# Routing tile by tile with the sample tile second, a direct table for the slots of the first four expert pairs, and expert loads held until the first gather

## The edit

The tiles are worked in the order 0, 4, 1, 2, 3, so that the sample tile is second and the last one has 128 rows. Each tile's experts are chosen as soon as its logits are there (`pick`), by fewer operations on one tile; ranks are accumulated on TensorE tile by tile (`ranks`), with chosen experts kept as two one-hot sets. For the first four pairs, a second and smaller table is accumulated tile by tile (`first_slots`, `first_tables`, `first_tokens`): a rank is compared with 0 to 63 directly and the comparison is the matmul's weights. The first four gathers read their indices from it. The general table (`all_slots`) and the stacked choice weights move on TensorE behind the gate/up of pair 0, and the operations on VectorE that read them behind `hidden` of pairs 0 to 2. After y, SyncE loads experts 3 and 4 only; 5, 6 and 7 wait for the first gather. The last tile's x1 store is issued by ScalarE.

The core of the diff:

```diff
+MARK = 1024
+QUICK = 4
+ORD = (0, 4, 1, 2, 3)
...
-    put("before", P, (p[:, None] < p[None, :]))
+    put("before", P, (p[:, None] < p[None, :]) - MARK * np.eye(P))
...
 # SyncE
-            for t in range(TT):
-                if t == TT - 1:
-                    sp.wait_ge(s_y, TT)
-                    for s in range(3, 8):
-                        load_parts(s, experts_d[s])
-                sp.wait_ge(s_x1, t + 1)
+            for i in range(TT - 1):
+                t = ORD[i]
+                sp.wait_ge(s_x1, i + 1)
                 rows = P if t < 4 else NS
                 sp.dma_start(x1_d[t * P:t * P + rows], x_tm[0:rows, t, :]).then_inc(s_x1s, 16)
+            sp.wait_ge(s_y, TT)
+            for s in range(3, 5):
+                load_parts(s, experts_d[s])
             sp.wait_ge(s_gx[0], 16)
-            sp.wait_ge(s_x1t, TT)
+            for s in range(5, 8):
+                load_parts(s, experts_d[s])
+            sp.wait_ge(s_x1t, TT + 1)
             sp.wait_ge(s_x1s, 16 * TT)
             load_parts(11, experts_d[11])
...
 # TensorE, in the loop over tiles of y (i = 1 to 4, t = ORD[i])
                     for k in range(KD):
+                        if i == TT - 1 and half == 1 and k == 4:
+                            router(3)
+                            ranks(2)
...
-                    if half == 0 and t > 1:
-                        router(t - 2)
+                    if half == 0:
+                        if i == TT - 1:
+                            m.then_inc(s_yh, 1)
+                        if i == 2:
+                            pe.wait_ge(s_cbu, 9)
+                            turn_x1(0)
+                        elif i == 3:
+                            router(1)
+                            turn_x1(2)
+                        elif i == 4:
+                            turn_x1(3)
+                            ranks(1)
                 m.then_inc(s_y, 1)
-                if t == 1:
-                    pe.wait_ge(s_cbu, 9)
-                turn_x1(t - 1)
-            router(TT - 2)
-            turn_x1(TT - 1)
-            router(TT - 1)
-            pe.wait_ge(s_cbu, 9)
-            stay_active(17)
...
-            mm(rank_of[:, 0], before, sel[:, 0], start=True, stop=True)
...
+                if i == 2:
+                    router(0)
+                    turn_x1(1)
+                elif i == 3:
+                    router(2)
+                    ranks(0)
+            ranks(3)
+            for i in range(3):
+                first_tables(i)
+            stay_active(8)
+            turn_x1(4, range(4))
+            turn_x1(4, range(4, KD))
+            first_tables(3)
+            router(4)
+            stay_active(8)
+            ranks(4)
+            first_tables(4, range(1), "first")
+            first_tables(4, range(1, QUICK))
             stay_active(15)
...
+            def ranks(i):
+                pe.wait_ge(s_msk, picked_by(("pick", i)))
...
+                for c in range(2):
+                    mm(rank_of[:, i], before, chosen[:, c, i], start=i == 0 and c == 0, stop=c == 1, skip_group_check=True)
+                for c in range(2):
+                    m = mm(rank_of[:, i + 1:TT + 1], ones, chosen[:, c, i:i + 1].to_broadcast([P, TT - i, NE]),
+                           start=False, stop=i == TT - 1 and c == 1, skip_group_check=True)
+                m.then_inc(s_pre, 1)
+
+            def first_tables(i, pairs=range(QUICK), step="slots"):
+                pe.wait_ge(s_msk, picked_by((step, i)))
+                for n in pairs:
+                    m = mm(first_table[:, 0, 0] if n == 0 else first_table[:, 1, n - 1],
+                           first_oh[i % 3][:, n].rearrange("p e r -> p (e r)"), token[:, i],
+                           start=i == 0 and n < 2, stop=i == TT - 1, skip_group_check=True)
+                m.then_inc(s_pre, 1)
...
 # TensorE, in the loop over pairs
-            pe.wait_ge(s_idx, 1)
             turn_tokens(0, 0, 16)
             for n in range(PAIRS):
...
                 gate_up(pair_slots(n), u, ...)
+                if n == 0:
+                    choice_weights()
+                    all_slots()
                 turn_tokens(n + 1, (n + 1) % 4, 16 * ((n + 1) // 4 + 1))
+                if n == 1:
+                    pe.wait_ge(s_row, 1)
...
 # GpSimd
             pool.wait_ge(s_x1s, 16 * TT)
-            pool.wait_ge(s_idx, 1)
...
+                if n < QUICK:
+                    pool.wait_ge(s_qi, 1 if n == 0 else 2)
+                elif n == QUICK:
+                    pool.wait_ge(s_idx, 1)
-                gather(xg[n % 4], idx_i[:, n:n + 1], s_gx[n % 4])
+                gather(xg[n % 4], (idx_q if n < QUICK else idx_i)[:, n:n + 1], s_gx[n % 4])
...
 # VectorE
+            def pick(i):
...
+                tt_(lg, ps[0:r, 6, i * 36:(i + 1) * 36], br[0:r], ALU.add).then_inc(s_msk, 1)
...
+                L(tr_(gm, gl, AX, ALU.max))
+                L(v.scalar_tensor_tensor(gk, gl, gm, C("ramp", r)[:, 0:NG], ALU.is_ge, ALU.add))
+                L(tr_(gt, gk, AX, ALU.max))
+                L(ts_(pn, gk, gt, -BIG, ALU.is_lt, ALU.mult))
+                L(tt_(e.rearrange("p (g e) -> p g e", g=NG), el.rearrange("p (g e) -> p g e", g=NG),
+                      pn.unsqueeze(2).to_broadcast([r, NG, EPG]), ALU.add))
+                L(v.max(top, e))
+                L(v.scalar_tensor_tensor(key, e, top[:, 0:1], C("ramp", r), ALU.is_ge, ALU.add))
+                L(v.scalar_tensor_tensor(key, e, top[:, 1:2], key, ALU.is_ge, ALU.add))
+                L(v.max(k8, key))
+                tt_(chosen[0:r, :, i], key.unsqueeze(1).to_broadcast([r, 2, NE]),
+                    k8[:, 0:2].unsqueeze(2).to_broadcast([r, 2, NE]), ALU.is_equal).then_inc(s_msk, 1)
+
+            def first_slots(i, n0=0, n1=QUICK):
...
+                v.scalar_tensor_tensor(first_oh[i % 3][:].rearrange("p n e r -> p (n e) r")[:, e],
+                                       rank_of[:, i, e].unsqueeze(2).to_broadcast(shape), float(MARK),
+                                       C("iota")[:, 0:CAP].unsqueeze(1).to_broadcast(shape), ALU.add, ALU.is_equal
+                                       ).then_inc(s_msk, 1)
+
+            def first_tokens(n0, n1, step):
...
+                v.scalar_tensor_tensor(idx_q[:, n0:n1], held, float(EMPTY), C("lim")[:, 0:n1 - n0],
+                                       ALU.add, ALU.min).then_inc(s_qi, 1)
...
+            for i in range(3):
+                norm_tile(i)
...
+            pick(0)
+            pick(1)
+            norm_tile(3)
+            pick(2)
+            dve.wait_ge(s_yh, 1)
+            L(y_rows(4, 0))
+            half_stats(4, 0)
+            for i in range(3):
+                first_slots(i)
+            pick(3)
+            dve.wait_ge(s_y, TT)
+            L(y_rows(4, 1))
+            L(half_stats(4, 1))
+            row_moments(4)
...
+            L(normed(4, 0, 1))
+            inverse_std(4, P)
+            shifted(4, 0, 1)
+            L(normed(4, 1, 2))
+            shifted(4, 1, 2)
+            first_slots(3)
+            pick(4)
+            first_slots(4, 0, 1)
+            first_tokens(0, 1, "first")
...
+            first_slots(4, 1, QUICK)
+            first_tokens(1, QUICK, "table")
```

More of the change, by code:

```diff
@@ L120, in constants @@
     put("fold2", P, p[:, None] % CAP == np.arange(CAP)[None, :])
-    put("i4", P, np.tile(np.arange(NG), (P, 1)))
-    put("i8", P, np.tile(np.arange(EPG), (P, 1)))
+    put("ramp", P, np.tile(-np.arange(NE) / 64.0, (P, 1)))
     put("e64", P, np.tile(CAP * np.arange(NE), (P, 1)))
-    tok = p[:, None] + P * np.arange(TT)[None, :]
-    put("tokid", P, np.stack([np.where(tok < T, tok + c_ * T - EMPTY, 0) for c_ in range(2)], 1))
-    put("valid", P, tok < T)
+    put("lim", P, np.where(p == 0, T - 1, EMPTY)[:, None] * np.ones((1, QUICK - 1)))
+    tok = p[:, None] + P * np.array(ORD)[None, :]
+    held = np.stack([np.where(tok < T, tok + c_ * T - EMPTY, 0) for c_ in range(2)], 1)
+    put("tokid", P, held)
     put("iv", P, np.tile(np.arange(OVT), (P, 1)))
@@ L203, in hybrid_step @@
         xa_hi, xa_lo = under(0, [("xa_hi", [P, KD, T]), ("xa_lo", [P, KD, T])])
[L204 to L207, removed]
+        oh_lo, oh_hi = under(4096, [("slot_in_pair", [P, 2 * TT, P]), ("pair_of_slot", [P, 2 * TT, EVEN])])
+        first_oh1, first_oh2, chosen = under(7168, [("first_slots1", [P, QUICK, 2, CAP]), ("first_slots2", [P, QUICK, 2, CAP]),
+                                                    ("chosen", [P, 2, TT, NE])])
         wo_late, m_hi = under(0, [("w_out_late", [P, 3, 2, D]), ("merged_hi", [P, 2, KD, P])])
@@ L255, in hybrid_step @@
         oTs = tile3(spare + 896, 4, NS)
+        earlier, = under(0, [("earlier", [P, 2 * P + 2 * TT])])
         lg_s = sb("lg_s", [P, NS + PAST])
@@ L282, in hybrid_step @@
         row_f = sb("row_f", [P, COLS])
-        past_f, tok_f, sixty_f = (work[:, at:at + COLS] for at in (6656, 6688, 6720))
```

(269 more changed lines are left out.)

165 lines of the change are left out of this document (35 added, 130 removed).

## The computation

```python
def decoder_layer(x, ...):
    y, st = token_mixer(x, ...)                       # ends in y = merged @ w_out
    x = layer_norm(ALPHA * x + y, ln1_g, ln1_b)       # x1
    return layer_norm(ALPHA * x + hier_moe(x, ...), ln2_g, ln2_b), st

def hier_moe(t, ...):                                 # t: 544 tokens
    g_logit = t @ w_rg + b_rg                         # 4 groups
    g_idx = argmax(g_logit); g_w = softmax(g_logit)[g_idx]
    e_logit = (t @ w_re + b_re)[g_idx]                # 8 experts of that group
    e_val, e_idx = top_k(e_logit, 2)
    e_w = softmax(e_val) * g_w
    # of 32 experts (1024 -> 128 -> 1024), each token uses two
    hid = silu(t @ w_eg) * (t @ w_eu)
    return sum over the two of e_w * (hid @ w_ed)
```

## The kernel as it stood

| what | value |
|---|---|
| time, median of three runs | 645.4 us |
| the profiled execution's own time, and its span | 645.41 us, 643.6 us |
| PE, DVE, ACT, POOL busy | 604.2, 301.0, 150.9, 71.0 us |
| last y matmul, first gather issued, first expert matmul | 469.92, 494.90, 501.87 us |
| one pair in the steady part, by the chain of waits (start of one pair's gate/up to the next) | 6.75 us |
| DMA, 520 to 560 us and 560 to 590 us | share 1.02, 414 GB/s in both |
| DMA, 455 to 465 us | share 0.00 |

### One profiled run, no edit

The page is one execution under the profiler, slowest core; times in us unless marked ns, Lnnn a source line. Parts: engine busy times, 40 slices in busy tenths (PEclk is TensorE's granted clock), DMA queues, the critical chain, the costliest instruction groups (busy, mean ns, idle before and its releaser), DMA issues.

```text
span 643.6 us, 10433 instructions
## 1 busy us (share of the span) xinstructions
PE 604.2 (94%) x4204; PEld 484.7 (75%) x4204; DVE 301.0 (47%) x591; ACT 150.9 (23%) x305; POOL 71.0 (11%) x75
## 2 busy tenths in 40 slices
PE   5999999999998999899999999999986899999984
PEld 5999776789975665799999999988876555555431
DVE  5434452544427767624435545465468122222237
ACT  4101011210046345700002121221020322323222
POOL 0101400300032000000000000000002133322115
PEclk9999999999999999999999999999979899999998
DMA  9635211346406727232343321199186899999865
GB/s 346 223 94 165 71 66 66 108 154 207 140 2 197 203 56 221 63 99 71 127 149 119 126 66 54 55 395 415 70 314 240 327 403 418 415 416 413 323 244 215
DMA packets 46383, 126.38 MB, mean 196 GB/s; under 512 B 6305, under 2 KB 19745, under 8 KB 42114
## 3 DMA queue, kind: packets, MB, share of 16 engines
q1 hardware_dynamic: 40288, 114.10, 49.0%
q0 software_dynamic: 4752, 8.93, 3.8%
q10 hardware_dynamic: 1298, 2.73, 1.1%
HBM read 116.49 MB, written 17.43 MB: 208 GB/s over the span
## 4 chain that ended last, share of the span: by engine, by line
PE 83%; DVE 7%; DMA 4%; ACT 3%; issue 2%; SPq 0%; POOLq 0%; DVEq 0%; ACTq 0%
PE ps L747 9%; PE ps L745 9%; PE ps L746 9%; PE ps L1163 9%; PE ps L740 6%; PE ps L1178 4%; PE ps L830 4%; PE ps L832 3%; PE ps L831 3%; PE ps L1038 3%; PE ps L1039 3%; PE ps L1037 2%; PE ps L1103 2%; PE ps L1104 2%; PE ps L1105 2%
## 5 line engine op out<-in xcount | busy, mean ns | idle before, releaser
L745 PE MATMUL ps<-xa_hi,w_hi 128*128 128x272 f32 x496 | 143.4, 289 | 0.9 <-DVE o_parts L1791 0.9
L747 PE MATMUL ps<-xa_hi,w_lo 128*128 128x272 f32 x496 | 143.3, 289 | 0.0
L746 PE MATMUL ps<-xa_lo,w_hi 128*128 128x272 f32 x496 | 142.7, 288 | 0.0
L1601 DVE CAST w_hi<-w_ring 128x1024 fp32r<-128x1024 f32 x49 | 35.2, 718 | 139.5 <-PE ps L747 66.3
L745 PEld LDWEIGHTS ps<-xa_hi,w_hi 128*128 128x128 f32 x496 | 93.4, 188 | 2.1 <-issue 2.0
L746 PEld LDWEIGHTS ps<-xa_lo,w_hi 128*128 128x128 f32 x496 | 93.4, 188 | 0.0
L747 PEld LDWEIGHTS ps<-xa_hi,w_lo 128*128 128x128 f32 x496 | 93.2, 188 | 0.0
L1603 DVE TENSOR_TENSOR w_lo<-w_ring,w_hi 128x1024 fp32r<-128x1024 f32 x49 | 61.7, 1259 | 1.7
L1163 PE MATMUL ps<-arena,work 128*64 128x256 f32 x416 | 52.8, 390 | 2.2 <-ACT work L1438 2.2
L1542 POOL DMA_INDIRECT work<-x_rows,idx_i x13 | 13.3, 1026 | 324.2 <-DVE idx_i L2015 296.1
L1163 PEld LDWEIGHTS ps<-arena,work 128*64 128x64 f32 x416 | 31.3, 140 | 16.8 <-ACT work L1438 2.7
(11 more groups left out here) (311 smaller groups left out, 986.4 us busy)
## 6 DMA issues: line engine op xcount, KB each, us to landing
w_ring<-w_tiles SPq DMA_DIRECT2D x52, 512.0 KB, 3.7
arena<-experts SPq DMA_DIRECT2D x26, 1024.0 KB, 13.8
arena<-experts SPq DMA_DIRECT2D x26, 512.0 KB, 16.8
arena<-kT_pool SPq DMA_DIRECT2D x16, 256.0 KB, 3.1
out<-arena SPq DMA_DIRECT2D x4, 1024.0 KB, 6.2
arena<-v_pool SPq DMA_DIRECT2D x16, 256.0 KB, 3.0
arena<-token_rows SPq DMA_DIRECT2D x8, 512.0 KB, 7.1
arena<-w_out SPq DMA_DIRECT2D x5, 512.0 KB, 4.4
```

What stands on the lines that cost most here:

```text
L745: mm(out, w_hi[b][:, w], x_hi[:, k_x, cols], start=start, stop=False)
L746: mm(out, w_hi[b][:, w], x_lo[:, k_x, cols], start=False, stop=False)
L747: return mm(out, w_lo[b][:, w], x_hi[:, k_x, cols], start=False, stop=stop)
```

## Expected

It took a serial chain from y to the gather, then 16 TensorE pairs with DMA full at 414 GB/s, as bounds. Gain 4, minus 2 for later y, plus 2 slack: about 4 us faster, 641 us, range 635 to 645.5.

## Timing with the edit

The kernel needs nearly the same time, 0.45% more.

The changed kernel takes 647.81 us (median of 17 runs, 646.44 to 651.81) against 645.4 us before (17 runs, 642.47 to 647.59). The ratio is 1.0045 with a 95% interval of 1.0033 to 1.0058: slower by 0.33 to 0.58%, about 2 to 4 us.

The account below looks back on a forecast made before the run.

Parts of the forecast that it names:

- what would bind: From the end of y: a serial, mostly VectorE chain to the gather, then 16 TensorE pairs with DMA full at 414 GB/s.
- the later y: Between the y matmuls on TensorE: router, rank and transpose matmuls standing there delay the last y by some 2 us.
- the gain of 4 us in the DMA engines' idle time around the gather: Weight loads after y: full-rate loss of about 7 plus 2 us before becomes some 5 to 6 us, a gain of 4.
- the chain to the gather: After the last y: one tile's normalizing, transposes, logits, ranks and index take about 12 us in place of 23.8.
- the stream's end moves only by idle time: After y the same bytes must be moved, so the end moves only by slack and DMA idle time that disappears.
- 2 us of slack: At the last pair: last down weights land at 601 or later, pair starts at 596.97; estimated some 2 us of slack.
- a first pair 9 to 10 us earlier: Start of the pairs after routing: the shorter chain may start the first pair 9 to 10 us earlier, not all kept.
- The way named for a slower kernel: Interleaved matmuls wait for VectorE, pushing y back 7 us; the stream starts later, about 649 us; chance of slower 0.10.

## Review

### Why the prediction was wrong

The prediction was 641 us, faster, in a range of 635 to 645.5; measured was 647.81 us, slower by 0.45%.

**The main cause.** The stream of expert weights sets the end, and the change made it end later. The weights of the last pair's gate/up landed at 605.43 us, 4.8 us later than before (600.6), where they had been 3.1 us early. The pair starts right behind them, at 605.57 us, 1.9 us later than before; TensorE waits 3.2 us for weights in all, and before it waited for none. With a stream shortened by 7.9 MB the changed kernel takes 640.59 us and the kernel before 644.68: the routing does gain some 4 us, and the stream takes them back and more. Putting the held loads of experts 5 to 7 back behind y brought the changed kernel to 646.0 us, level with the one before; putting only that wait into the kernel before cost it some 9.5 us (654.95 us).

**Right: what would bind.** The prediction said that the lead of the routing would not all arrive, since the DMA engines run full at 414 GB/s, and that TensorE would then wait for weights. Both are so.

**Right: the later y.** Router, transposes and ranks between the y matmuls were said to delay y by 2 us; it was 2.8 (470.19 to 473.01 us for the loads that y releases). In full-rate DMA time this cost 2.7 us (4.0 us lost from 470 to 475 us against 1.3), nearly all of the 2.9 us by which the stream stood still longer.

**Wrong: the gain of 4 us in the DMA engines' idle time around the gather.** The step was that 9 us of full rate were lost there before and only 5 to 6 would be after, since the gather would land about 17 us after y. It landed 20 us after y (493.05), and from 480 us on 8.3 us were lost (1.7 + 4.95 + 1.45 + 0.2), against 8.1 before: the term was worth nothing. The loads of experts 3 and 4 were in after about 10 us, as forecast; the chain to the gather was mis-sized: 15.4 us from y to the gather's issue, where about 12 were forecast. VectorE began on the last y at 474.50, 1.5 us after y was done, because it was still choosing experts for the tile before: it had stood idle from 465.67 to 470.17 until TensorE had ranked the third tile. From the last x1 (479.37) to the first operation on the logits (483.31) took 3.9 us, where 2 were assumed: eight filler matmuls held up the transposes until 479.70, although the first half of x1 was ready at 477.92, and transposes, copies and router came one behind the other. From there to the gather were 5.1 us more.

**Wrong: the stream's end moves only by idle time.** The prediction let it do so, as the same bytes were still to be moved after y. But the last pair's weights landed 4.8 us later for only 2.9 us more of idle time. Part of the other 2 us may be the last store of x1, which comes after y and is now 512 KB in place of 128: 0.39 MB more, an estimated 0.9 us at 414 GB/s. It is not shown, and the kernel before with the loads held, where this store is unchanged, had the same 2 us (12.3 us later for 10 us of idle time). So their cause stays open.

**Too small, and from a wrong row: 2 us of slack.** The step set the landing of the last down weights (601 or later) against 596.97 us as the start of the last pair. That is pair 14; pair 15 starts at 603.66, and the weights it waits for first, those of gate/up, landed at 600.6. So the slack was 3.1 us. That the term was near is luck.

**Too large: a first pair 9 to 10 us earlier.** The gather was 6.5 us earlier, the first pair 4.9 (496.96 against 501.87 us), and pair 12 3.1. The gather had landed at 493.05, but TensorE was in 15 filler matmuls until 494.91; they took 5.96 us, at a granted clock of 0.59 from 490 to 495 us. The general table and the choice weights then stood 1.55 us between pairs 0 and 1 (500.63 to 502.18).

**The sum again.** The prediction had the stream 2 us earlier (4 gained, 2 lost to y) and 2 us of slack, together 4 us faster. Measured, the stream was 4.8 us later (2.7 for the later y, 0.2 for the gap, some 2 that are not idle time) and the slack 3.1: 1.7 us, and 1.9 at the last pair. The last scatter then took 3.88 us to land where it had taken 3.16. Why is not shown; it took 3.16 us too in the three other runs in which no pair waited for weights, and 3.57 in the kernel before with loads held. That makes 2.6 us, and the profiled spans differ by 2.4.

The way named for a slower kernel, y pushed back by 7 us, did not happen; less was enough.

### What to carry to other kernels

Where a load stream runs full to the end, first add up the time in which it stands still, from the point that releases it on: an earlier start of the compute is worth only what that sum shrinks by, plus the slack. The sum is a first estimate and here fell 2 us short of the delay in both kernels with held loads; so read the slack and the delay from the landing of the last pair's weights against the pair's start. A wait that keeps loads out of the way of one urgent transfer can cost nearly its whole length in such a stream (9.4 us at the last pair for 10 us of idle time); letting them overlap made the gather 4 us slower but was the cheaper of the two here. And count the pairs in the chain before naming the last one.

### What the runs showed of the hardware

- The stream's rate did not depend on who waited for it: 411 to 418 GB/s at DMA shares of 1.02 and 1.03 in the full stretches from 520 to 600 us, before and after, gathers and scatters among the loads.
- A gather of a pair's rows landed in 4.65 us while the loads were held, and in 8.6 us beside them; ScalarE's store of the last x1 tile (512 KB) took 3.5 us while they were held and 7.8 us beside them.
- The granted clock right after the first gather differs between executions of the same instructions: from 500 to 505 us it was 0.66 in the profile of the kernel before and 1.00 in that of the one with the shorter stream, which up to there is the same; the gate/up of pair 0 took 5.04 and 3.67 us. In the 5 us before, TensorE had been busy for 1.83 us in the first and 3.90 us in the second. The Trainium skill, page "TensorE: Matmul & The Clock Gate", section "What's actually happening", knows two levels, 1.2 and 2.4 GHz; the lowest stretch read here, 475 to 480 us before, has 0.50, the lower level throughout.
